# Twelve token tiles instead of six in the first groups of the input projection, with later and denser modulation groups and weight casts

## The edit

NB goes from 6 to 12. The ring of hxT becomes twelve slots for the first twelve tiles: six stay in their own buffer, six lie in the second half of the arena ARW (W16 from element 8192), which the odd pieces of w_mod use too; later tiles use the first six slots alone. The rope table gets twelve slots instead of eight. The pieces 4 and 5 of w_mod, which were issued right behind the modulation groups 2 and 3, are now issued at tiles 12 and 13, the second of them after the tiles in the arena have been read and stored. The eight later modulation groups sit at tiles 14, 16, ..., 28 instead of 8, 11, ..., 29, and the 32 casts are issued at tiles 12 to 33 instead of 7 to 30.

```diff
@@ -48,7 +48,7 @@
         self.nc.all_engine_barrier()
 
 
-NB = 6
+NB = 12
 RING = 6
 OWN_ORDER = ('ka', 'va0', 'qb0', 'va1', 'qb1', 'gates', 'vb0', 'kb0', 'vb1', 'kb1', 'qa')
 FIRST_GROUPS = (('va0', 'va1', 'gates'), ('ka',), ('vb0', 'vb1'), ('kb0', 'kb1'), ('qa',), ('qb0', 'qb1'))
@@ -56,6 +56,18 @@
 KIND_COLS = {'ka': (0, 512, 512), 'va0': (512, 1024, 512), 'va1': (1024, 1536, 512), 'gates': (1536, 3072, 32),
              'qa': (0, 0, 512), 'qb0': (512, 3104, 512), 'qb1': (1024, 3616, 512), 'kb0': (1536, 4128, 512), 'kb1': (2048, 4640, 512), 'vb0': (2560, 5152, 512), 'vb1': (3072, 5664, 512)}
 EVERY_TILE = ('ka', 'va0', 'va1', 'gates')
+
+
+def hx_slot(T):
+    return T if T < NB else T % RING
+
+
+def hx_before(T):
+    return T - NB if T < NB + RING else T - RING
+
+
+def stored_own(T):
+    return len([t for t in range(2, 34) if t < T and hx_slot(t) == hx_slot(T)])
 
 
 def tile_kinds(T):
@@ -84,8 +96,8 @@
             seq += [(T, k) for k in group if k in tile_kinds(T)]
     for T in range(NB, NT):
         kinds = [(T, k) for k in tile_kinds(T)]
-        m = 4 + (T - 8) // 3
-        if T >= 8 and (T - 8) % 3 == 0 and m < 12:
+        m = 4 + (T - NB - 2) // 2
+        if T >= NB + 2 and (T - NB) % 2 == 0 and m < 12:
             kinds = kinds[0:4] + [(m, 'modp')] + kinds[4:7] + [(m, 'mods')] + kinds[7:]
         seq += kinds
     use, first, last, nth = [], {}, {}, {}
@@ -109,17 +121,19 @@
     def at(what, T, kind, value):
         before[what].setdefault(first[(T, kind)], []).append(value)
 
-    for T in range(3):
+    for T in range(NB - 3):
         at('stats', T, 'va0', T + 3)
-    at('stats', 2, 'qa', 6)
-    at('stats', 2, 'qb0', 7)
+    at('stats', 2, 'qa', NB)
+    at('stats', 2, 'qb0', NB + 1)
     for T in range(2, NB):
         at('turn', T - 1, 'va0', T)
         at('modulate', T - 1, 'va0', T)
-    at('turn', 4, 'qb0', 6)
-    at('modulate', 5, 'qb0', 6)
-    for T in range(5):
+    at('turn', NB - 2, 'qb0', NB)
+    at('modulate', NB - 1, 'qb0', NB)
+    for T in range(NB - 4):
         at('load', T, 'va0', T + 4)
+    for i in range(3):
+        at('load', *((2, 'kb0'), (3, 'kb0'), (2, 'qb0'))[i], NB + i)
     for T in range(2, NB):
         at('hxt', T, 'va0', T)
     for T in range(NB, NT):
@@ -148,13 +162,13 @@
     s_wm, s_wa = sm.ring("wm_landed", 2), {k: sm.one("wa_" + k + "_landed") for k in KIND_COLS}
     s_sv, s_svz, s_eps, s_sel = sm.one("sv_ready"), sm.one("sv_zeroed"), sm.one("eps_set"), sm.one("constants_ready")
     s_mc, s_mt, s_vec = sm.one("mod_rows_copied"), sm.one("mod_added"), sm.one("vec_chain")
-    s_xt, s_rp = sm.ring("xt_landed", 4), sm.ring("rp_landed", 8)
+    s_xt, s_rp = sm.ring("xt_landed", 4), sm.ring("rp_landed", NB)
     s_row, s_gq, s_zt, s_pad, s_ones = sm.one("rows_landed"), sm.one("gq_scaled"), sm.one("zt_zero"), sm.one("pads_stored"), sm.one("ones_set")
     s_st, s_xs, s_pT, s_hx = sm.one("stat_chain"), sm.one("xs_ready"), sm.one("xT_ready"), sm.one("hxT_ready")
     s_pp = sm.one("proj_ready")
     s_rr, s_gt, s_cp, s_tn = sm.one("rope_read"), sm.one("gates_read"), sm.one("copied"), sm.one("norm_scaled")
     s_rope, s_sq, s_red, s_ln, s_rstd, s_nrm = sm.one("rope_out"), sm.one("sq_ready"), sm.one("sumsq_ready"), sm.one("log_ready"), sm.one("rstd_ready"), sm.one("normed_out")
-    s_hst = sm.ring("hxT_stored", RING)
+    s_hst = sm.ring("hxT_stored", NB)
     s_bt, s_n0, s_bm = sm.one("tables_landed"), sm.one("natten_first_landed"), sm.one("bias_mask_ready")
     local_kb1, last_mod = first[(35, 'kb1')] + 1, first[(11, 'modp')] + 1
     st = {n: sm.ring(n + "_stored", 2) for n in ('QA', 'KA', 'VA', 'QB', 'KB', 'VB')}
@@ -182,9 +196,11 @@
         xt = sb("xt", [128, 4, 1024])
         junk = sb("junk", [128, 1024], BF16)
         xs = sb("xs", [128, 3, 1024], BF16)
-        hxT = sb("hxT", [128, RING, 8, 128], BF16)
+        hxTr = sb("hxT", [128, RING, 8, 128], BF16)
+        hxTw = g.W16[:, 8192:8192 + (NB - RING) * 1024].rearrange("p (s k t) -> p s k t", s=NB - RING, k=8)
+        hxT = lambda T: hxTr[:, hx_slot(T)] if hx_slot(T) < RING else hxTw[:, hx_slot(T) - RING]
         st1 = sb("st1", [128, 3, 4])
-        rp = sb("rp", [128, 8, 128])
+        rp = sb("rp", [128, NB, 128])
         bg = sb("bg", [128, 32])
         gq = sb("gq", [128, 64])
         gk = sb("gk", [128, 64])
@@ -208,6 +224,10 @@
                 def load_w(m):
                     if m >= 2:
                         sp.wait_ge(s_pp, first[(m - 2, 'modp')] + 1)
+                    if m == 5:
+                        sp.wait_ge(s_pp, max(last[t] for t in range(RING, NB)) + 1)
+                        for t in range(RING, NB):
+                            sp.wait_ge(s_hst[t], 16)
                     sp.dma_start(out=wm[:, m % 2, :, :], in_=g.w_mod[:, m * 512:(m + 1) * 512].rearrange("(k p) n -> p k n", p=128)).then_inc(s_wm[m % 2], 16)
 
                 def loads(T):
@@ -215,12 +235,12 @@
                         sp.wait_ge(s_xs, T - 3)
                     src = g.ctx[T * 128:(T + 1) * 128, :] if T < 2 else g.x[(T - 2) * 128:(T - 1) * 128, :]
                     sp.dma_start(out=xt[:, T % 4, :], in_=src).then_inc(s_xt[T % 4], 16)
-                    if T >= 8:
-                        t = T - 8
+                    if T >= NB:
+                        t = T - NB
                         sp.wait_ge(s_rr, 2 * (use[first[(t, 'qa' if 2 <= t < 34 else 'ka')]].no + 1))
                         if 2 <= t < 34:
                             sp.wait_ge(s_rr, 2 * (use[first[(t, 'ka')]].no + 1))
-                    sp.dma_start(out=rp[:, T % 8, :], in_=g.rope[T * 128:(T + 1) * 128, :]).then_inc(s_rp[T % 8], 16)
+                    sp.dma_start(out=rp[:, T % NB, :], in_=g.rope[T * 128:(T + 1) * 128, :]).then_inc(s_rp[T % NB], 16)
 
                 sp.dma_start(out=cv[:], in_=g.cvec).then_inc(s_cv, 16)
                 load_w(0)
@@ -240,8 +260,8 @@
                         loads(t)
                     for t in before['hxt'].get(n, ()):
                         sp.wait_ge(s_hx, t + 1)
-                        sp.dma_start(out=g.HXT[t - 2], in_=hxT[:, t % RING].rearrange("p k t -> p (k t)")).then_inc(s_hst[t % RING], 16)
-                    if kind == 'modp' and 2 <= T < 10 and T + 2 >= 4:
+                        sp.dma_start(out=g.HXT[t - 2], in_=hxT(t).rearrange("p k t -> p (k t)")).then_inc(s_hst[hx_slot(t)], 16)
+                    if kind == 'modp' and 4 <= T < 10:
                         load_w(T + 2)
                     elif kind == 'qa':
                         sp.wait_ge(s_rope, 2 * (u.no + 1))
@@ -282,6 +302,8 @@
                             sp.dma_start(out=g.Kct[:, t - 8, :], in_=g.KCB[(t - 8) * 128:(t - 7) * 128, :]).then_inc(s_n0, 16)
                         else:
                             sp.dma_start(out=g.K45[:, t - 10, :], in_=g.KB[t - 6]).then_inc(s_n0, 16)
+                    if kind == 'ka' and T in (NB, NB + 1):
+                        load_w(4 + T - NB)
                     if (T, kind) == (NB, 'ka'):
                         sp.wait_ge(s_zt, 1)
                         for c0 in (0, 72):
@@ -289,8 +311,8 @@
                                 sp.dma_start(out=g.VB[:, c, :], in_=zt[0:68, :]).then_inc(s_pad, 16)
                 sp.wait_ge(s_pad, 16 * 16)
                 sp.wait_ge(s_n0, 16 * 12)
-                for sl in range(RING):
-                    sp.wait_ge(s_hst[sl], 16 * len([t for t in range(2, 34) if t % RING == sl]))
+                for sl in range(NB):
+                    sp.wait_ge(s_hst[sl], 16 * len([t for t in range(2, 34) if hx_slot(t) == sl]))
                 for name in st:
                     for sl in range(2):
                         sp.wait_ge(st[name][sl], stored_before(NT + sl, name))
@@ -336,7 +358,7 @@
                             pe.wait_ge(s_wa[u.kind], 16)
                         c0, _, w = KIND_COLS[u.kind]
                         for kc in range(8):
-                            mm = pe.matmul(bank[:, 0:w], lhsT=hxT[:, T % RING, kc, :], rhs=WA(u.kind)[:, kc, c0:c0 + w], start=(kc == 0), stop=(kc == 7))
+                            mm = pe.matmul(bank[:, 0:w], lhsT=hxT(T)[:, kc, :], rhs=WA(u.kind)[:, kc, c0:c0 + w], start=(kc == 0), stop=(kc == 7))
                     mm.then_inc(s_pp, 1)
 
             @block.scalar
@@ -419,13 +441,14 @@
                 def modulate(T):
                     gi, si = (2, 3) if T < 2 else (0, 1)
                     ve.wait_ge(s_pT, T + 1)
-                    if T >= RING:
-                        ve.wait_ge(s_pp, last[T - RING] + 1)
-                        earlier = len([t for t in range(2, 34) if t < T and t % RING == T % RING])
-                        if earlier:
-                            ve.wait_ge(s_hst[T % RING], 16 * earlier)
+                    if T == RING:
+                        ve.wait_ge(s_pp, first[(3, 'modp')] + 1)
+                    if T >= NB:
+                        ve.wait_ge(s_pp, last[hx_before(T)] + 1)
+                        if stored_own(T):
```

(17 more changed lines are left out.)

## The computation

```python
sh1, sc1, g1, sh2, sc2, g2 = split(silu(c) @ w_mod + b_mod, 6)
hx = rmsnorm(x, norm1_g) * (1 + sc1) + sh1        # D_MODEL = 1024
hc = rmsnorm(ctx, norm1_g) * (1 + sc1c) + sh1c
px = hx @ w_in      # q_a k_a v_a o_a gates_a q_b k_b v_b merge
pc = hc @ w_in      # q_a k_a v_a gates_a k_b v_b
# q_a, k_a: 2-D rope; q_b, k_b: rmsnorm over each head of 64
hx_a = bidirectional_mlstm(...)                   # 8192 + 256 tokens
na_x = neighbourhood_attention(...)               # 16 heads, 8 x 16 window
x = x + g1 * merge(hx_a, na_x, ...)
x = x + g2 * swiglu(rmsnorm(x) * (1 + sc2) + sh2)
```

## Where the time went without the edit

| What | Value |
|---|---|
| Time, median of 3 runs | 3307.74 us (3301.53 to 3307.76) |
| The profiled execution's own time | 3311.94 us |
| Its span on the slowest core, core 3 | 3310.3 us (3282.8 to 3310.3 over the cores) |
| Mean granted TensorE clock, cores 0 to 7 | 0.960 to 0.965 of full speed |
| TensorE (PE) busy | 3038.3 us, 92% of the span |
| VectorE (DVE), ScalarE (ACT), GpSimd (POOL) busy | 1426.3, 1337.7, 1156.3 us |
| Hardware DMA queue q1 (issued by SyncE) | 419.42 MB, 41.4% of the 16 engines' span |
| Software DMA queue q0 (issued by GpSimd) | 42.60 MB, 10.3% |

### One profiled run, no edit

One profiled execution on the slowest core, in us unless ns is written; L12 is line 12 of the kernel. 1 busy time (PEld: TensorE's weight loads), 2 busy tenths in 40 slices (PEclk: granted clock), 3 DMA queues, 4 the chain that ended last, 5 costly groups with the idle time before them and its releaser, 6 DMA issues. The chain is left out here.

```text
span 3310.3 us, 66206 instructions; the slowest of 8 cores (3282.8 to 3310.3 us)
## 1 busy us (share of the span) xinstructions
PE 3038.3 (92%) x21869; PEld 1510.0 (46%) x21869; DVE 1426.3 (43%) x3271; ACT 1337.7 (40%) x2956; POOL 1156.3 (35%) x944
## 2 busy tenths in 40 slices
PE   2599999999988999799887699999799999999999
PEld 1244444444545666444544344444344444444444
DVE  1254555555643444355877466666511111111111
ACT  1144444545667989366766333333111011101100
POOL 1054444443544000144443489898600100110011
PEclk7799999999999999799998899999899999999999
DMA  8938899866854443585453676754571110110111
GB/s 205 171 97 188 204 175 199 161 156 157 215 139 123 117 123 103 168 271 185 158 201 107 229 200 191 209 187 169 200 157 58 64 33 32 64 64 20 45 51 39
DMA packets 235242, 466.25 MB, mean 141 GB/s; under 512 B 24384, under 2 KB 103264, under 8 KB 231328
## 3 DMA queue, kind: packets, MB, share of 16 engines
q1 hardware_dynamic: 198816, 419.42, 41.4%
q0 software_dynamic: 36096, 42.60, 10.3%
HBM read 352.28 MB, written 176.36 MB: 160 GB/s over the span
## 5 line engine op out<-in xcount | busy, mean ns | idle before, releaser
L339 PE MATMUL pP<-ARB,hxT 128*128 128x512 bf16 x1920 | 437.4, 381 | 13.6 <-DVE spare L469 13.6
L339 PE MATMUL pP<-WA,hxT 128*128 128x512 bf16 (+1 forms) x2112 | 383.3, 333 | 37.2 <-DMA WA<-w_in 25.6
L2161 ACT ACTIVATE sgl<-pG 128x512 f32<-128x512 f32 x176 | 105.1, 597 | 764.7 <-PE pG L2135 764.7
L2095 POOL TENSOR_TENSOR xo<-xo,z 128x512 f32<-128x512 f32 x64 | 80.9, 1264 | 831.5 <-DVE z L2180 831.5
L2172 DVE TENSOR_TENSOR ARB<-pU,sgl 128x512 bf16<-128x512 f32 x176 | 121.7, 691 | 492.6 <-PE pU L2140 483.3
L2152 PE MATMUL pO<-Wd,ARB 128*128 128x512 bf16 x1408 | 305.2, 379 | 0.0
L339 PEld LDWEIGHTS pP<-ARB,hxT 128*128 128x128 bf16 x1920 | 184.2, 98 | 233.8 <-issue 25.9
L339 PEld LDWEIGHTS pP<-WA,hxT 128*128 128x128 bf16 x2112 | 173.7, 98 | 231.6 <-issue 49.4
L970 PE MATMUL pMg<-ARB,W5m 128*128 128x512 bf16 x1024 | 254.9, 395 | 17.6 <-ACT GT L1076 10.8
L2152 PEld LDWEIGHTS pO<-Wd,ARB 128*128 128x128 bf16 x1408 | 137.9, 98 | 166.0
L1460 ACT ACTIVATE ARW<-pS 128x768 bf16<-128x768 f32 (+1 forms) x256 | 191.8, 799 | 45.5 <-PE pS L1388 42.9
(11 more groups left out here) (245 smaller groups left out, 5459.0 us busy)
## 6 DMA issues: line engine op xcount, KB each, us to landing
xt<-x SPq DMA_DIRECT2D x96, 512.0 KB, 9.9
ARW<-w_mod SPq DMA_DIRECT2D x12, 2048.0 KB, 17.0
Vt<-VB SPq DMA_DIRECT2D x272, 65.0 KB, 2.2
Vr<-VA SPq DMA_DIRECT2D x67, 258.0 KB, 4.9
VA<-VAo SPq DMA_DIRECT2D x66, 258.0 KB, 5.0
SG<-GT SPq DMA_DIRECT2D x32, 512.0 KB, 5.0
HS<-H SPq DMA_DIRECT2D x32, 512.0 KB, 3.4
Ht<-HS SPq DMA_DIRECT2D x32, 512.0 KB, 8.7
```

The costliest lines, as they stand in the source:

```text
L339: mm = pe.matmul(bank[:, 0:w], lhsT=hxT[:, T % RING, kc, :], rhs=WA(u.kind)[:, kc, c0:c0 + w], start=(kc == 0), stop=(kc == 7))
L2161: ac.activation(out=sgl[:, q % 3, :], in_=pG[q % 3][:], func=AF.Silu).then_inc(s_sil, 1)
```

## Timing with the edit

The kernel needs nearly the same time, 0.42% more.

| | Before | Changed |
|---|---|---|
| Median over all runs | 3306.78 us (9 runs) | 3326.5 us (9 runs) |
| Ratio, changed to before | | 1.0042, 95% interval 1.003 to 1.0055 |
| Profiled execution: own time, span of the slowest core | 3311.94, 3310.3 us (core 3) | 3317.96, 3316.3 us (core 4) |
| Mean span of the eight cores in the profiled execution | 3298.9 us | 3303.9 us |

The ratio leaves out executions in which one die ran at a lower granted clock, the medians don't, so the ratio is the number to go by: the kernel is 0.42% slower, some 14 us. The traced execution of the kernel before (3311.94 us) was slower than its median and that of the changed kernel (3317.96 us) faster than its own, so the two traces stand 6 us apart and not 14. They show where time is lost, and its size only roughly.

The account below looks back on a forecast made before the run. DMA was taken to bound the head until about 170 us, TensorE behind it. A head gain of about 0 to 5 us, perhaps a 6 us stall, and 2 us charged summed to about 4 us less: 3303 us, range 3286 to 3319.

Parts of the forecast that it names:

- The head is bound by DMA until about 170 us: In the head, up to about 170 us: DMA bounds, TensorE behind it; hardware queue at 79 GB/s, 13 us a further tile.
- the VA group: First uses in the head: seven or eight tiles through near 151 us, the rest about 4 us each, ending near 171 us.
- Tile 12 starts near 327 us: End of the twelve-tile head: VA group ends near 171 us, the other 90 uses take 156 us.
- the head gains about 0 to 5 us: Tile 12 near 327 us against 341 before, which included 13 us of modulation groups and their stall that now come later.
- a stall of 6 us at a modulation group: Possible stall named beside the head's gain of about 0 to 5 us.
- The 55 us of DMA work that move behind tile 12: Tiles 12 to 33: four w_mod pieces and six casts added to about 384 us, share 0.91 to 0.98, charged 2 us.
- The strongest way to the other side: VA group crawls until 185 us, or late stores stall TensorE from tile 12: 3322 us; slower by over 0.2% had 0.24.

## Looking back

### Why the prediction was wrong

Forecast were 3303 us (3286 to 3319), some 4 us less than before, with 24% on slower. Measured was a kernel 0.42% slower (ratio 1.0042, interval 1.003 to 1.0055), with a median of 3326.5 us. The main cause: at tile 12 the changed kernel puts into one stretch of SyncE's queue what had been apart, the 2 MB piece 4 of w_mod and right behind it 16 stores of zero pads, while the first three casts run beside them. The pads take 35 us to issue, and the VA store of tile 12 behind them goes out that late. ScalarE waits 20 us for the buffer slot that this store holds, and TensorE stalls. Over tiles 14 to 16 the stall is 20.9 us in the mean over the cores, where the kernel before stalled 7.3 us at tiles 8 and 9. With the pads issued singly at tiles 46 to 61 and piece 4 in the head, everything else as changed, the projection ended 12.0 us earlier and the kernel took 1.000 of before (0.9989 to 1.0012).

Point by point:

- *The head is bound by DMA until about 170 us, each further tile brings about 1.07 MB and so 13 us, and the VA group (the first kind of uses) ends near 171 us.* Held in the main. The sizes in the trace add up to 1,090 KB, 1.12 million bytes, which makes 14 us by the same rate; measured were 10.6 us a tile between the gates of tiles 5 and 10. The group ended at 165 us in the mean, and ScalarE waited there for x tiles and VA slots (47.8 and 8.9 us on the slowest core).
- *Tile 12 starts near 327 us.* It did, at 327.4 us in the mean, partly by luck: the VA group ended 6 us earlier than forecast, and the uses behind it took 162 us and not 156.
- *Before, it started near 341 us, so the head gains about 0 to 5 us, and perhaps a stall of 6 us at a modulation group.* The start was misread: on the core it was taken from, tile 12 starts at 346.9 us, and at 344.5 in the mean. So it came 17.1 us earlier, of which 5.6 were groups put off, 7.3 the old stall and 4.2 the head's own gain. The 4.2 lie in the range forecast, but between the two kernels with the pads at tiles 46 to 61 the head's gain was 0.1 us, and executions of the same work differ by several us there (the VA group's end came at 165.3 to 171.3 us in five kernels that do the same up to it), so a gain of the head is not shown. The old stall was not the modulation group's own: with the pads taken away from tile 6 of the kernel before, and its groups left alone, it vanished.
- *The 55 us of DMA work that move behind tile 12 raise a share of 0.91 to 0.98, and cost 2 us.* This step failed. It spread the moved work over 22 tiles, while the first 35 us behind tile 12 got a w_mod piece and three casts, and it left out the pads altogether: they are tied to NB, so raising NB took them from a stretch with a mean DMA share of 0.42 and no cast to this one. Instead of 2 us there were 20.9 us of stall, of which 7.3 were there before. What the step said of the long stretch was right: from tile 17 to 33 the tiles took their floor of 17.9, 18.7 or 19.9 us within 0.3 us, and no time was lost to denser casts.
- *The strongest way to the other side: the VA group crawls, or the denser casts make stores late and TensorE stalls tile after tile, 3322 us.* The time was met, and a store was late, but the form was another: the VA group did not crawl, three tiles stalled, and the store was late because its issue was, behind piece 4 and the pads.

Neither the pads nor piece 4 explain the stall alone. With the pads alone moved into the head, tile 14 ran at its floor, but an x tile came late and tiles 15 to 17 lost 15.5 us. With piece 4 alone moved, stalls went from 20.9 to 17.4 us. With both moved, or with the pads at tiles 46 to 61 and piece 4 in the head, 7 us remained, at tiles 16 and 17. They are the rest of the change's cost: with the pads at tiles 46 to 61 in both kernels, the changed one is 6.5 us behind at tile 65 (960.3 against 953.8 us). What sets those 7 us, pieces 5 and 6 being 22 us apart or the casts beside them, was not told apart; both are closer together by the change. Nor was the head a free place for the pads: with pads and piece 4 there, tile 12 came 9.0 us later, all of it behind the VA group. With the pads alone there, the stretch behind that group took only 2.2 us more.

### What to carry to other kernels

When a constant like the number of tiles in flight changes, look for every piece of work whose place is tied to it, also the small ones without a consumer nearby: here 16 zero fills, moved without being meant to be, took the gain back together with one 2 MB load ahead of them. Judge moved DMA work at the place where it lands, by what is issued in the same 30 us of the same queue, not by the mean share of a long stretch. And give fills that nobody waits for a place of their own, one at a time, where the queue is quiet: the kernel before, too, lost its 7.3 us of stall once they were moved (with the fills at tiles 46 to 61 it took 0.9982 of its time, interval 0.9961 to 1.0004, so a gain is likely but not shown).

### What the runs showed of the hardware

A DMA share of 0.2 need not mean that the queue is idle. In the kernel before, from about 239 us on, the pads ran by themselves (one digit is 0.45 us):

```profile
DMA  0915689985333222222222222222222222222222
GB/s 0 146 64 127 282 350 392 380 301 208 129 111 111 102 102 97 92 102 92 92 97 92 97 97 97 92 92 97 97 92 102 92 92 97 97 92 102 92 92 97
```

A steady 0.2 to 0.3 at 92 to 102 GB/s, while SyncE still needs about 1 us to issue each: this looks like 4 of the 16 DMA engines at work, which no view of the trace shows engine by engine. The Trainium skill, page "DMA: Bandwidth & Descriptors", section "Why a DMA increments its semaphore by 16 and not by 1", says that a transfer is spread over the largest number of engines, up to 16, that divides the slowest dimension of both sides. A pad covers 68 rows, which makes 4, and the trace agrees with its quarter share. If so, a store behind the pads that uses these four engines too is whole only after them; no run shows that. A VA store issued right behind the pads, at 250.6 us, took 14.3 us to land, but the share was 0.26 in its first 3 us alone and 0.89 in the rest, so its time can't be put down to the pads. That the number 68 is the cause was not tried.

SyncE took longer to issue the same 16 stores where more was under way: 16.0 us with no cast and no 2 MB load (15.1 to 16.5 over the cores), 24.4 us beside casts (23.2 to 24.4), 34.8 us behind a 2 MB load and beside casts (30.9 to 37.6). While it issues, nothing behind is issued either.
